# Running the norm tiles three ahead in a V/K/Q projection loop, with Q in groups of four

## The edit

The first two weight loads change places: K's is now issued ahead of V's. The loop over V and K now pushes the norm to tile m + min(m, 3) before V tile m, and goes on into np_b in the same count; K still follows V by four rounds. The constants and Q's weights are issued in rounds 6 and 7 instead of 9 and 10, and now behind the round's projections. The Q chunks have a loop of their own; the norm is pushed there to tile 4j + 6 of np_b, so four tiles are issued in front of the first Q of each group of four and none in front of the other three.

```diff
--- before.py
+++ after.py
@@ -419,36 +419,38 @@
                 psP_free[s] = DVE.mark(DVE.eng.tensor_copy(out=VA[:, rglob, :, 0:128],
                                                            in_=psP[s][:].rearrange("p (h d) -> p h d", h=NH)))
 
+            load_w(0, [(512, 512, 0)])
             load_w(1, [(1024, 512, 0)])
-            load_w(0, [(512, 512, 0)])
             ht_chunk_free = [None] * 4
             np_a = NormPipe(list(range(16, 32)), lambda i: i * 128, lambda i: None)
             np_b = NormPipe(list(range(0, 16)), lambda i: i * 128, lambda i: ht_chunk_free[i // 4])
             ev0 = np_a.advance(0)
             DVE.need(ev0)
             tk_hth = DVE.mark(DVE.eng.tensor_copy(out=HTH[:], in_=HT[:, :, 0:2]))
-            LAGV, LAGK = 0, 4
-            for s in range(32 + LAGK + 1):
-                if s < 16:
-                    np_a.advance(s)
-                elif s < 32:
-                    np_b.advance(s - 16)
-                if s == 9:
-                    late_consts()
-                if s == 10:
-                    load_w(2, [(0, 512, 0)])
-                mv = s - LAGV
-                if 0 <= mv < 16:
-                    v_tile(1, mv, 16 + mv, np_a.advance(mv))
-                m = s - LAGK
-                if 0 <= m < 16:
-                    j, r = m // 4, m % 4
+            def norm_to(g):
+                g = min(g, 31)
+                if g < 16:
+                    return np_a.advance(g)
+                np_a.advance(15)
+                return np_b.advance(g - 16)
+
+            for m in range(20):
+                norm_to(m + min(m, 3))
+                if m < 16:
+                    v_tile(1, m, 16 + m, np_a.advance(m))
+                if m >= 4:
+                    j, r = (m - 4) // 4, (m - 4) % 4
                     k_chunk(0, r, j, SO, np_a.advance(4 * j + 3))
                     if r == 3:
                         ht_chunk_free[j] = PE.last()
-                elif 16 <= m < 32:
-                    j, r = (m - 16) // 4, (m - 16) % 4
-                    q_chunk(2, r, j, np_b.advance(4 * j + 3))
+                if m == 6:
+                    late_consts()
+                if m == 7:
+                    load_w(2, [(0, 512, 0)])
+            for mq_ in range(16):
+                j, r = mq_ // 4, mq_ % 4
+                norm_to(16 + min(4 * j + 3 + 3, 15))
+                q_chunk(2, r, j, np_b.advance(4 * j + 3))
             flush_deferred()
             rdy_all = np_b.advance(15)
             norm_done = [state["last_sq"], state["last_xn"], state["last_tr"]]
```

## The computation

```python
h = rmsnorm(x, mix_norm_g[i])          # x: (4, 4096, 1024)
z = h @ w_in[i]                        # w_in: (1024, 4096)
q, k, v, g_attn, cb, cc, ch, g_conv = jnp.split(z, split_at, axis=-1)   # 512 columns each
...
o_attn = diff_attention(q[:, :, 0], q[:, :, 1], k[:, :, 0], k[:, :, 1], vh, lam)
...
x = x + jnp.concatenate([o_attn, o_conv], axis=-1) @ w_out[i]
...
return rmsnorm(x, final_norm_g)
```

## Where the time went without the edit

| | us |
|---|---|
| median of 3 runs | 1118.3 |
| lowest, highest | 1117.09, 1119.78 |
| profiled execution | 1119.1 |
| its span, slowest core | 1117.9 |
| its other cores | 1108.3 to 1117.1 |
| TensorE busy | 894.4 (80%) |
| ScalarE busy | 600.5 (54%) |
| VectorE busy | 573.4 (51%) |

### One profiled run, no edit

One profiled execution on the slowest core, in us unless ns is written; L12 is line 12 of the kernel. 1 busy time (PEld: TensorE's weight loads), 2 busy tenths in 40 slices (PEclk: granted clock), 3 DMA queues, 4 the chain that ended last, 5 costly groups with the idle time before them and its releaser, 6 DMA issues.

```text
span 1117.9 us, 17920 instructions; the slowest of 8 cores (1108.3 to 1117.9 us)
## 1 busy us (share of the span) xinstructions
PE 894.4 (80%) x6408; PEld 466.7 (42%) x6408; DVE 573.4 (51%) x1076; ACT 600.5 (54%) x709; POOL 124.6 (11%) x154
## 2 busy tenths in 40 slices
PE   0556567899999996778798888888988894799994
PEld 0222233444444442444455555455545552444442
DVE  0433347634335665997546432544255324366775
ACT  1222135551221112667888888888988891255443
POOL 2111112101111001010000000000000000012221
PEclk9987799999999998989989999999999896899997
DMA  8311414124444001900000000000000002423332
GB/s 155 109 42 56 94 60 149 57 38 38 38 38 39 1 1 21 150 1 1 1 2 1 1 2 1 1 2 1 1 1 2 1 2 60 129 94 114 113 124 84
DMA packets 37925, 51.09 MB, mean 46 GB/s; under 512 B 18512, under 2 KB 29392, under 8 KB 37840
## 3 DMA queue, kind: packets, MB, share of 16 engines
q0 software_dynamic: 25504, 13.11, 10.5%
q1 hardware_dynamic: 12336, 36.85, 10.0%
HBM read 54.67 MB, written 8.39 MB: 56 GB/s over the span
## 4 chain that ended last, share of the span: by engine, by line
PE 58%; DVE 21%; issue 9%; ACT 6%; DMA 3%; DVEq 1%; SPq 1%; POOL 0%; ACTq 0%; POOLq 0%
PE psA L741 16%; PE psP L369 14%; PE psS L657 9%; PE psP L414 6%; PE psG L938 5%; PE psY L894 5%; DVE ARENA L667 3%; DVE ARENA L766 3%; DVE ARENA L352 2%; DMA ARENA<-x 2%; ACT ARENA L314 2%; ACT ARENA L673 2%; DVE ARENA L752 1%; DVE ARENA L790 1%; ACT QT L927 1%
## 5 line engine op out<-in xcount | busy, mean ns | idle before, releaser
L741 PE MATMUL psA<-VA,ARENA 128*128 128x129 bf16 x3168 | 278.5, 231 | 60.9 <-DVE ARENA L766 32.6
L681 ACT ACTIVATE ARENA<-psS,biasB 128x1024 bf16<-128x1024 f32 x248 | 254.7, 1140 | 28.4 <-PE psS L659 27.9
L741 PEld LDWEIGHTS psA<-VA,ARENA 128*128 128x128 bf16 x3168 | 195.2, 102 | 173.8 <-issue 167.7
L369 PE MATMUL psP<-ARENA 128*128 128x512 bf16 x1024 | 240.4, 390 | 4.7 <-DVE ARENA L553 3.5
L657 PE MATMUL psS<-QT,KT 64*128 64x512 bf16 x396 | 158.5, 401 | 21.6 <-DVE MIXC L570 8.2
L659 PE MATMUL psS<-QT,KT 64*128 64x512 bf16 x396 | 161.8, 409 | 0.0
L369 PEld LDWEIGHTS psP<-ARENA 128*128 128x128 bf16 x1024 | 101.6, 101 | 133.1 <-issue 26.7
L667 DVE SCALAR_TENSOR_TENSOR ARENA<-T_unit,psS 128x1024 f32<-128x1024 f32 x64 | 75.5, 1215 | 140.8 <-PE psS L659 140.3
L414 PE MATMUL psP<-ARENA 128*128 128x512 bf16 x256 | 69.0, 429 | 50.2 <-DVE ARENA L352 50.2
L673 ACT ACTIVATE ARENA<-ARENA,negM 128x1024 bf16<-128x1024 f32 x64 | 73.1, 1148 | 41.9 <-DVE ARENA L667 38.4
L681 ACT ACTIVATE ARENA<-psS,biasA 128x1024 bf16<-128x1024 f32 x84 | 87.5, 1113 | 12.4 <-PE psS L659 12.4
(11 more groups left out here) (109 smaller groups left out, 941.7 us busy)
## 6 DMA issues: line engine op xcount, KB each, us to landing
ARENA<-x SPq DMA_DIRECT2D x32, 512.0 KB, 3.5
KT<-x SPq DMA_DIRECT2D x16, 512.0 KB, 4.2
y<-VA SPq DMA_DIRECT2D x16, 512.0 KB, 2.9
ARENA<-w_in POOLq DMA_DIRECT2D x4, 1024.0 KB, 16.6
ARENA<-w_in POOLq DMA_DIRECT2D x16, 256.0 KB, 9.2
ARENA<-w_out POOLq DMA_DIRECT2D x2, 1024.0 KB, 12.8
ARENA<-w_g POOLq DMA_DIRECT2D x2, 1024.0 KB, 24.1
KT<-p SPq DMA_DIRECT2D x4, 512.0 KB, 10.1
```

The costliest lines, as they stand in the source:

```text
L369: ins = PE.eng.matmul(psP[s][:], lhsT=WB[buf][:, c, wcol0:wcol0 + 128], rhs=HT[:, c, tokc * 512:(tokc + 1) * 512], start=(c == 0), stop=(c ...
L681: tk_E[i] = ACT.mark(ACT.eng.activation(out=ET[e][:], in_=psS[b][:], func=AF.Exp, bias=bias, scale=1.0))
L741: ins = PE.eng.matmul(acc_region(r), lhsT=ET[e][:, j * 512 + sb_ * 128: j * 512 + (sb_ + 1) * 128], rhs=VA[:, kt, h, :], start=(t["first"] ...
```

## A guess before measuring

A V/K round was taken as bound by TensorE's own transposes, V, bound matmul and K, about 4.6 us at full clock. Terms -43 - 2 + 5 - 2 = -42 us gave 1076 us, range 1064 to 1092.

## Measured

Change in run time: -2.9%.

The kernel after takes 1086.83 us (median of 8 runs, 1083.15 to 1088.92) against 1119.57 us before (median of 8, 1117.09 to 1122.45). The ratio is 0.9705, with a 95% interval of 0.9688 to 0.9722: 33 us, or 2.9%, faster. The forecast was 1076 us in a range of 1064 to 1092.

What follows compares the result with a forecast made beforehand.

Steps and rivals of the forecast that it cites:

- the V/K rounds: Rounds 4 to 11 of the V and K loop: V reads an earlier round's eviction, saving 8 x 5.4 = 43 us.
- the start: First rounds of the V and K loop, where two tiles are pushed per V: perhaps 2 us saved.
- the change of pipes: Between the two norm pipes: the hole moves earlier and is partly filled, saving 2 us.
- the Q part: Q chunks, four norm tiles in a burst ahead of four Q: 51 us against some 46, so 5 us lost.
- The clock in that term: V and K rounds: TensorE at full clock because the 4 us hole is gone, a round about 4.6 us.
- Its holes, 11, 8 and 1 us: Estimated TensorE waits before three of the four groups of Q, plus 16 Q at about 1.95 us: 51 us.
- its case for ending slower: Clock stays lower, dense rounds need 8 us or more, bursts cost 10 us each with slow Q: 1122 us; slower 0.02.
- The refill hole: TensorE's hole between the two norm pipes: moves earlier and is partly filled, saving 2 us.
- The weight order: Swap of the two weight loads: costs nothing, as everything requested early has landed before the first eviction.
- What arrives at the end: After the Q chunks only TensorE's dense stage depends on the saving, so all 42 us arrive: 1076 us.

## Afterwards

### Why the prediction was right in direction and 11 us too low

The forecast was 42 us saved: 43 in the V/K rounds, 2 at the start, 2 at the change of pipes, less 5 lost in the Q part. Measured were 32.7 us saved. The stages below are those of one core, read in both traces, unless it says otherwise.

**The main cause.** The gain is the broken chain in the V/K rounds. Before, the norm step for a tile was issued directly in front of the V product that reads it, so a round ran K matmuls, ScalarE's copy and squares, VectorE's scaling and eviction, V, in series: 10.2 us a round, of which TensorE idled 4.1. After, V reads an eviction issued in an earlier round. The eight rounds from V tile 4 to V tile 12 went from 81.5 to 36.2 us, 45.4 us less. With the lead taken out again and nothing else, they took 81.4 us and the whole kernel 1142.7 us. The forecast had this step, with 43 us; in the median over the eight cores it measured 43.3 us (81.2 to 37.9).

**The clock in that term.** Of the 45.4 us, 29.4 are TensorE's idle time gone and 16.0 are the same matmuls running faster: the granted clock went from 0.79 to 1.00, a mix of the 1.2 and 2.4 GHz levels to the upper one throughout. The forecast said that the clock would be full without the 4 us hole. It was on two cores; on four others it was 0.95, because one set of eight matmuls behind a wait of 2.31 us took 3.25 to 3.58 us, and their rounds took 37.9 us. The Trainium skill, "TensorE: Matmul & The Clock Gate", section "What's actually happening", says that the default state is the throttled one and that activity releases it. The trace agrees: eight matmuls take 1.89 us in the closed-up rounds and 2.33 to 3.57 us right behind a 4 us wait.

**The term that was mis-sized.** The forecast gave back 5 us in the Q part, where four tiles are pushed in front of every fourth chunk; measured, 11.8 us. Its holes, 11, 8 and 1 us, were nearly right: 11.2, 8.8 and 2.1 us from bound matmul to the next Q. Of the 6.8 us between, the holes are 2.1, and what was left out of the sum is the larger part, the clock: behind the holes four chunks took 3.58, 2.93, 2.35 and 2.95 us against 1.89, 4.3 us together, and the granted clock of the stretch fell from 1.00 to 0.83. The forecast named a slow Q in its case for ending slower and put nothing for it into the sum. With one tile in front of each of the first nine chunks instead, the same nine tiles and loads, the stretch took 41.9 us instead of 59.4 and the kernel 1069.5 us instead of 1086.8. So the grouping gives back about a third of what the lead could have brought: 49.6 us with the chunks spread, 32.7 with them grouped.

The groups are costly by their place in the order. Q needs only the eviction of the first of the four steps (it began at 141.70 us), but TensorE did not start it before four sets of transposes, which reached 149.9, and those wait for evictions behind squares that stand behind the last Q's copy and square on ScalarE, and for x tiles whose buffers come free only inside the group. The Trainium skill, "TensorE: Matmul & The Clock Gate", section "Architectural detail: the array is 16× 32×32, not 1× 128×128", says that the queues of ScalarE and VectorE are strict FIFO, and that TensorE's can pull weight loads ahead of matmuls in flight. The trace agrees for ScalarE: the square of an x tile that had already landed (the last x load before it was issued at 130.4 us, and loads took 3.5) began at 139.6 us, only after that copy and square. On TensorE the fourth set of transposes held Q until 11.2 us had passed.

**The start.** Forecast 2 us saved by pushing two tiles per V; measured 1.7 us lost on the core read, and 0.6 us saved in the median of the cores (V tile 4 at 57.3 us before, 56.7 after). The extra transposes stand in front of the next V and wait for x and VectorE, and take back what the lead gives: with a lead of one tile V tile 4 started at 49.3 us instead of 56.7, in the median.

**The change of pipes.** Forecast 2 us saved, measured 4.6 from V tile 12 to the first Q. The refill hole itself is not filled: TensorE waits 4.64 us for the first scaled tile in both kernels. What shrank are the waits behind it (2.06 and 1.92 us before, 1.21 at most after), where V products now stand between the transposes. That is 1.9 us less idle time; the other 2.7 us are less busy time at a granted clock of 0.91 instead of 0.88.

**The weight order.** Forecast no effect. With the old order put back the first V started at 32.8 us against 33.1 (medians of the cores), waiting for an eviction and not for weights in either order. No ratio of times was had for it.

**What arrives at the end.** The rest of the program, dense on TensorE, took 891.3 us before and 893.1 after, so nearly all of the stage's gain arrives, as forecast. The five differences sum to -34.6 us on that core; the timed medians differ by 32.7. The 2 us between them lie in the spread of the cores (1073 to 1088 us in the timed executions), which no run here resolves further.

Set against the forecast, the Q part is 6.8 us worse, the start 3.7 and the rest of the program 1.8, while the rounds are 2.4 us better and the change of pipes 2.6: 7.3 us in all on that core, out of the 10.8 us by which the timed median lies above 1076. The remainder is that spread and a reference that lay 1.3 us higher when timed again. The misses had both signs, so that part of them cancelled; the mechanism of the rounds was right, that of the start and of the refill hole was not.

### What to carry to other kernels

Where a projection reads a tile that is normalized just in front of it on the same engines, issue the norm one tile earlier: one tile is enough to break the chain (most rounds 4.1 to 4.7 us against 10.05). Here a lead of three gained 10 us over a lead of one, at a slow load and at the change of pipes above all, and gave 7.4 of them back at the start. Keep the pushes even, one for each product; four in a group put the latency of all four in front of a product that needs only the first, and here that cost 17 us against spread ones. Price a hole on TensorE by its length and then again by the slower matmuls behind it.

### What the runs showed of the hardware that was not expected

The same wait had different clocks behind it on different cores. In the kernel after, TensorE waits 2.31 us ahead of the same transposes in the rounds on every one of the six cores whose clock was otherwise full. On cores 2 and 5 the eight V matmuls behind it took 1.89 us, the upper level; on cores 3, 4, 6 and 7 they took 3.25 to 3.58 us, mostly the lower one. On core 2 a shorter hole of 2.08 us further on was followed by chunks of 2.35 and 2.95 us. So the length of the last wait alone did not tell which level followed, and one hole made 1.7 us of difference between cores that run the same program.

An x tile of 512 KB, which lands in 3.8 us by the median of that core's 32, took 12.06 us on core 2 of the kernel with a lead of one, while 1 MB of weights was loading from another queue. That the weights caused it was not tested.
